# Scan of a state-space layer: features times time steps moved from VectorE to ScalarE

### What does this kernel compute?

```python
def ssd_chunked(xh, dt, a, bm, cm):
    xdt = (xh * dt[..., None]).reshape(bsz, c, CHUNK, g, j, p)
    adt = jnp.moveaxis((dt * a).reshape(bsz, c, CHUNK, g, j), 2, -1)
    a_cs = jnp.cumsum(adt, axis=-1)
    seg = a_cs[..., :, None] - a_cs[..., None, :]
    ldec = jnp.exp(jnp.where(causal, seg, -jnp.inf))
    cb = jnp.einsum('bclgn,bcsgn->bcgls', cc, bc)
    y_diag = jnp.einsum('bcgjls,bcsgjp->bclgjp', cb[:, :, :, None] * ldec, xdt)
    decay_states = jnp.exp(a_cs[..., -1:] - a_cs)
    states = jnp.einsum('bclgn,bcgjl,bclgjp->bcgjpn', bc, decay_states, xdt)
    ...
    y_off = jnp.einsum('bclgn,bcgjpn,bcgjl->bclgjp', cc, prev, jnp.exp(a_cs))
    return (y_diag + y_off).reshape(bsz, l, g, j, p)
```

### Which lines change?

VectorE no longer makes XD in its `pre`. ScalarE makes it in the new `steps`, right behind the exponential of the same unit: eight copies of 128x64, each scaled by the time step of its head, a column of one value per partition. TensorE (diag) and GpSimd (XE) wait for the last copy. The buffers and the values stay the same.

```diff
@@ tensor_second, post
         pe.wait_ge(*at("sd_E", c, g))
+        pe.wait_ge(*at("sd_XD", c, g))
@@ vector_second, pre
-        V.scalar_tensor_tensor(e, e, 1.0, bc(B.CB, 1, 8), ALU.min, ALU.mult).then_inc(*up("sd_E0", c, g))
-        x = B.XN[:, c, 512 * g:512 * g + 512].rearrange("p (h q) -> p h q", h=8)
-        for n in range(8):
-            dve.wait_ge(*at("xb_turned", n, c // 4))
-        if c:
-            dve.wait_ge(*at("sd_diag", c - 1, g))
-            dve.wait_ge(*at("sd_XE", c - 1, g))
-        V.tensor_tensor(B.XD[i], x, bc(B.DT[:, c, hs], 2, 64), ALU.mult).then_inc(*up("sd_E0", c, g, "x", also=[("sd_E", c, g)]))
+        V.scalar_tensor_tensor(e, e, 1.0, bc(B.CB, 1, 8), ALU.min, ALU.mult).then_inc(*up("sd_E", c, g))
@@ scalar_second
+    def steps(c, g):
+
+        x = B.XN[:, c, 512 * g:512 * g + 512].rearrange("p (h q) -> p h q", h=8)
+        act.wait_ge(*at("dt"))
+        for n in range(8):
+            act.wait_ge(*at("xb_turned", n, c // 4))
+        if c:
+            act.wait_ge(*at("sd_diag", c - 1, g))
+            act.wait_ge(*at("sd_XE", c - 1, g))
+        for h in range(8):
+            A.activation(B.XD[(2 * c + g) % 2][:, h, :], x[:, h, :], ACT.Copy, scale=B.DT[:, c, 8 * g + h:8 * g + h + 1]).then_inc(
+                *up("sd_x", c, g, h, also=[("sd_XD", c, g)] if h == 7 else ()))
...
         pre(c, g)
+        steps(c, g)
         if two:
             square(*two)
@@ pool_second, ends
-        pool.wait_ge(*at("sd_E", c, g))
+        pool.wait_ge(*at("sd_XD", c, g))
```

More of the change, by code:

```diff
@@ L3149, in pre @@
         i = (2 * c + g) % 2
-        e, hs = B.E[i], slice(8 * g, 8 * g + 8)
+        e = B.E[i]
         dve.wait_ge(*at("sd_cb_ps", c, g))
```

### Where does the old version spend its time?

How to read it: one execution, slowest core, us unless ns; L and a number is a source line. 1 busy time by engine, 2 the same in 40 slices (tenths; PEclk the granted TensorE clock), 3 DMA queues, 4 the chain that set the end, 5 groups by cost and what they waited for, 6 DMA issues and landing times.

```text
span 1976.7 us, 24199 instructions
## 1 busy us (share of the span) xinstructions
PE 1921.7 (97%) x9188; PEld 1511.1 (76%) x9188; DVE 1413.6 (72%) x2175; ACT 853.4 (43%) x1449; POOL 617.7 (31%) x444
## 2 busy tenths in 40 slices
PE   8999989999999999999999999999999999999998
PEld 6778766788648787777788877888787877777886
DVE  7668777513279998455357799899999877694729
ACT  6343385333356862555312233444225554362421
POOL 3555400452201222676444000000002663235422
PEclk9999999999999999999999999999999999999999
DMA  7322341442501122211233211111123223455302
GB/s 276 127 70 84 94 142 33 170 150 81 152 24 33 43 86 86 85 65 43 93 121 128 75 42 56 54 64 54 64 96 130 89 75 135 159 194 210 117 32 85
DMA packets 71275, 193.71 MB, mean 98 GB/s; under 512 B 11054, under 2 KB 20431, under 8 KB 70648
## 3 DMA queue, kind: packets, MB, share of 16 engines
q1 hardware_dynamic: 71016, 192.17, 28.4%
q10 hardware_dynamic: 144, 0.00, 0.0%
HBM read 148.71 MB, written 46.71 MB: 99 GB/s over the span
## 4 chain that ended last, share of the span: by engine, by line
PE 65%; DVE 21%; ACT 4%; issue 3%; POOL 3%; DMA 3%; SPq 0%; DVEq 0%; ACTq 0%; POOLq 0%
PE psum L264 62%; DVE m L2200 5%; DVE m L3072 3%; PE psum L267 3%; DMA m<-in_w 2%; POOL m L309 1%; DVE m L3093 1%; ACT m L299 1%; POOL m L2574 1%; DVE m L319 1%; DVE m L3211 1%; ACT m L2507 0%; DVE m L2269 0%; ACT m L2420 0%; DVE m L3244 0%
## 5 line engine op out<-in xcount | busy, mean ns | idle before, releaser
L264 PE MATMUL psum<-m,m 128*128 128x512 f32 (+8 forms) x8388 | 1845.6, 388 | 32.0 <-DVE m L319 9.6
L264 PEld LDWEIGHTS psum<-m,m 128*128 128x128 f32 (+4 forms) x8388 | 1427.2, 186 | 422.4 <-issue 110.7
L309 POOL TENSOR_TENSOR m<-m,m 128x1024 fp32r<-128x1024 f32 x113 | 285.6, 2531 | 995.4 <-ACT m L299 995.1
L3072 DVE SCALAR_TENSOR_TENSOR m<-m,m,m 128x1024 f32<-128x1024 f32 x240 | 311.0, 1298 | 6.3
L299 ACT ACTIVATE m<-m 128x1024 fp32r<-128x1024 f32 (+2 forms) x158 | 165.2, 1048 | 344.1 <-PE psum L264 206.4
L267 PE MATMUL psum<-m,m 128*128 128x128 f32 x784 | 109.9, 276 | 14.3 <-ACT m L1453 6.5
L267 PEld LDWEIGHTS psum<-m,m 128*128 128x128 f32 x784 | 88.3, 141 | 29.5 <-ACT m L1453 8.6
L2200 DVE TENSOR_SCALAR_CACHE_REDUCE m<-m,m 128x896 bf16<-128x896 f32 (+4 forms) x130 | 102.9, 848 | 1.1
L2574 POOL TENSOR_TENSOR m<-m,m 128x384 f32<-128x384 f32 (+5 forms) x48 | 72.9, 1535 | 43.1 <-DVE m L2324 38.5
L2324 DVE CUSTOM_DVE_ANT_0 m<-psum,m 128x128 f32<-128x128 f32 (+3 forms) x64 | 48.4, 756 | 40.0 <-PE psum L264 22.0
L2420 ACT ACTIVATE m<-m,m 128x1024 bf16<-128x1024 f32 (+1 forms) x62 | 64.1, 1035 | 26.4 <-DVE m L2227 26.4
(11 more groups left out here) (318 smaller groups left out, 1631.2 us busy)
## 6 DMA issues: line engine op xcount, KB each, us to landing
m<-in_w SPq DMA_DIRECT2D x156, 512.0 KB, 3.5
scr_hscr<-m SPq DMA_DIRECT2D x4, 2048.0 KB, 6.7
m<-scr_hscr SPq DMA_DIRECT2D x4, 2048.0 KB, 10.6
scr_turned<-scr_strip SPq DMA_DIRECT2D x8, 575.5 KB, 12.3
m<-in_x SPq DMA_DIRECT2D x4, 1024.0 KB, 7.9
scr_gscr<-m SPq DMA_DIRECT2D x16, 256.0 KB, 4.2
m<-in_x SPq DMA_DIRECT2D x2, 2048.0 KB, 7.9
m<-scr_turned SPq DMA_DIRECT2D x8, 512.0 KB, 4.4
```

The lines of the kernel that those rows point to most:

```text
L264: return self.nc.tensor.matmul(out, lhsT, rhs, start=start, stop=stop, skip_group_check=True)
L309: k.nc.gpsimd.tensor_tensor(lo, raw, hi.bitcast(F32), ALU.subtract).then_inc(*k.up("w_lo", i))
L3072: V.scalar_tensor_tensor(o, u[:, j:j + 1024], w[:, j:j + 1], o, ALU.mult, ALU.add).then_inc(*up("cv_tap", m, j))
```

### How fast was the old version?

| | |
|---|---|
| time, median of 3 runs (lowest to highest) | 1984.2 us (1981.26 to 1984.56) |
| the profiled execution: its time, its span | 1978.35 us, 1976.7 us |
| TensorE matmul busy | 1921.7 us, 97% |
| VectorE busy | 1413.6 us, 72% |
| ScalarE busy | 853.4 us, 43% |
| GpSimd busy | 617.7 us, 31% |
| share of the chain that ended last | PE 65%, DVE 21%, ACT 4%, POOL 3%, DMA 3% |

### What happened to the run time?

About level: a run takes 0.29% more time than it did.

The changed kernel takes 1987.12 us (median of 12 runs, 1984.62 to 1988.93) and the kernel before 1981.81 us (12 runs beside them, 1979.21 to 1984.56). The ratio is 1.0029, with a 95% interval of 1.0021 to 1.0036. That is 5.7 us by the ratio and 5.3 us by the two medians.

A forecast was written before the change was run, and what follows sets the result against it. The prediction took TensorE to bound the scan. Its three delays, 2.4 + 0.5 + 3 = 6 us, led to a forecast of 1990 us, between 1984.5 and 1996.

The forecast's parts named there:

- VectorE gives almost nothing back: In the scan, VectorE loses 11.8 us of multiplications; at most the 2.3 us without a matmul can come back.
- A copy was estimated at 0.3 us: On ScalarE, each 64-column copy takes 0.3 us: 2.4 us per unit, 38 us in all.
- Unit (5,1): No gate projection here; TensorE already idles 1.00 us for the row copies, and the copies add their whole 2.4 us.
- Unit (4,1): Behind short unit (4,0), the exponential starts about 1.4 us later and the row copies come about 0.5 us late.
- Unit (7,1): Gate evacuation starts about 3 us later behind two units of copies, squares and scales; following transposes delay TensorE by that.
- Nothing given back later: After the three places, none of the 6 us is regained, because TensorE is the bound there too.
- In the other units the copies fit: In most g = 1 units row copies end about 3 us before TensorE's next chunk, so 2.4 us fit.

### Why was the prediction right, and where its steps missed?

**The cause.** ScalarE executes in program order, and the change puts eight copies, 1.90 us per unit of the scan, ahead of work that TensorE waits for. A unit (c, g) is one chunk of 128 tokens and one group of heads; there are 16. With the copies in units (3,1), (5,1), (7,0) and (7,1) alone, and VectorE making the product in the others, the kernel took 1984.60 us, 1.0027 of the kernel before; with the copies in the other twelve units alone it took 1981.09 us, 1.0006 with an interval of 0.9997 to 1.0015. So the loss comes with these four units and not with the amount of work. In the trace of the changed kernel the waits of TensorE in the scan are 6.1 us instead of 2.2, and transposes at half clock add 0.7 us.

**The forecast of 1990 us against 1987.12.** It was made on 1984.2 us, the median of three runs, a rise of 5.8 us or 0.29%. Against the later median of 1981.81 the rise is 5.3 us by the medians and 5.7 us by the ratio of 1.0029. The places were found by the right mechanism, work that stands behind the copies in ScalarE's order, but that the size agrees so well is in part luck: one term was much too large, one named the wrong place, and the half clock was not in it. The forecast's three terms are 2.4, 0.5 and 3 us; what the trace shows for them is 1.9, 0.7 (in another place) and 1.2 us, with 0.7 us or more of half clock on top.

**VectorE gives almost nothing back: right.** The forecast said that little of VectorE's 11.8 us of multiplications in the scan is on the path, at most 2.3 us. With 14 of the 16 left out and no copies made, the kernel took 1980.70 us beside 1979.84 before.

**A copy was estimated at 0.3 us: too dear.** Eight took 1.90 us, 0.24 us each from start to start, so 2.4 us per unit should have been 1.9. The Trainium skill bears on this, in "ScalarE: Activation LUTs", section "What ACT_TABLE_LOAD costs": an ACTIVATE with immediate scale and bias takes 186 ns plus 0.833 ns per column, a pointer operand of one value per partition adds about 93 ns, and back-to-back ones overlap by about 93 ns. By that page a copy of 64 columns with a pointer scale would be estimated at 332 ns, of which 239 ns show in a row of them; the trace agrees with 335 ns (median) and 238 ns.

**Unit (5,1), where TensorE already waited for ScalarE's row copies, 2.4 us: right place and mechanism, size off with the copy.** The wait went from 1.00 to 2.91 us, the whole of the copies.

**Unit (4,1), 0.5 us on the row copies: wrong place, similar size.** There was no wait for the row copies of (4,1). Its exponential was forecast 1.4 us later. It started 5.76 us later in the span, but 4.6 us of that lie ahead of the scan and 0.7 are TensorE's own wait, so against TensorE it came only some 0.4 us later. The wait of 0.71 us came one unit earlier, in (4,0), by a way the forecast didn't look at: copies of (3,1), row copies, scale, GpSimd's skip and decay, VectorE's addition, and only then a free PSUM bank. The row copies were seen as the last thing in ScalarE's turn that matters, but the scale behind them starts a chain through two other engines.

**Unit (7,1), 3 us behind the evacuation of the gate projection: right place, too large.** The evacuation came 1.3 us later against TensorE's first transpose and not 3, and the wait behind it grew by 1.24 us. The forecast added the copies of (7,0) and (7,1). Those of (7,0) fell into time in which ScalarE waited anyway, for the root that GpSimd computes for the scale and for VectorE's sums: from the exponential of (7,0) to that of (7,1) it is 5.04 us before and 5.12 after. The half clock behind the longer wait, 0.7 us on the transposes, wasn't in the forecast and made up for part of the excess.

**Nothing given back later: right.** From the end of the last transposes of that place to the end of the span it is 323.3 us before and 323.9 after.

**In the other units the copies fit: right.** With the copies in the twelve other units, (4,1) among them, TensorE's waits in the scan are 1.3 and 1.0 us, those of the kernel before (1.25 and 1.0).

### What carries over to other kernels?

Before moving work to an engine with free time, list what stands behind it in that engine's order and which of those things the bounding engine needs next, through other engines too: ScalarE was idle for 62 of the scan's 140 us, and that did not help at the three places where TensorE came to wait. A later place in the order can do worse: behind the scale, the same copies held up GpSimd and the kernel took 1.0048 of the time before instead of 1.0029. And relieving an engine that nobody waits for is worth nothing: taking VectorE's multiplications out of 14 of 16 units, with nothing in their place, left the time where it was.

### What did the runs show of the hardware?

The waits were paid for twice in places. With waits of 2.05 to 2.95 us TensorE's granted clock often fell to half for some microseconds: at the last transposes in all three kernels that waited 2.49 us or more there (changed kernel 2.49, copies in four units 2.58, copies behind the scale 2.95), and in none of the three that waited 1.25 us. With the copies behind the scale it also fell in a wait of 2.05 us for a PSUM bank. Behind the wait for the row copies the same 2.91 us was followed by half clock with the copies in four units and by full clock in the changed kernel, so the length of the wait alone doesn't decide it. Nor did every dip come with the change: ahead of the scan, where the programs are the same, the number of short dips differed from one profiled execution to the next. The Trainium skill, "TensorE: Matmul & The Clock Gate", section "What's actually happening", says that the gate has two states, 1.2 and 2.4 GHz, and that the slow one is the default which activity lifts. The rows agree on the two levels, with 0.50 and 1.00 and values between them only in windows that hold a change.

VectorE lost 11.8 us of multiplications, but its busy time fell by only 5 us, in part because other work of it became slower. Over the 16 units its product of the results with z went from 16.8 us (1052 ns each) to 20.4 us (1273 ns each). That is not the doing of the missing multiplication: with 14 of them left out and no copies on ScalarE it was 1058 ns, with the copies in four units 1182, in twelve 1273. In the timeline of the changed kernel this product (L3177) takes 0.69 us by itself and 1.42 us where GpSimd's skip (L3626) and decay (L3640) run beside it:

```profile
1591.36 1.29 POOL L3626 TENSOR_TENSOR m<-m,m 128x512 f32<-128x512 f32 x1 [1.24 <-ACT m L3483]
...
1591.78 1.42 DVE L3177 TENSOR_TENSOR m<-m,m 128x512 f32<-128x512 f32 x1
...
1592.61 1.49 POOL L3640 TENSOR_TENSOR m<-m,m 128x512 f32<-128x512 f32 x1
...
1617.76 0.69 DVE L3177 TENSOR_TENSOR m<-m,m 128x512 f32<-128x512 f32 x1
```

So the slower product comes with the copies. That this is contention of the two engines for memory is argued from the overlap of the rows, and no run isolated it.
